# Moving three small head-mean products later in TensorE's order (eight-core encoder trunk)

## The diff under test

The product of head 0 moves from behind the third `values` tile of head 1 to behind the first `mix` tile of the next pair. That of head 1 moves from behind the second of these `mix` tiles to behind the third. That of head 3 moves from behind the first 8 products of the first output job to behind 16 products, those of two jobs. ScalarE and VectorE take up their parts for heads 0 and 1 at the same places. Head 2 stays where it is. Since head 1's sums are now formed before head 0's are read, odd heads write to the second buffer `sums_last`, which only head 3 used.

```diff
-    values = [("v", h, m) for h in range(2) for m in range(DV_T)]
-    values.insert(DV_T + 3, ("head_mean", 0))
-    jobs += values
+    jobs += [("v", h, m) for h in range(2) for m in range(DV_T)]
     mixes = [("mix", 1, t) for t in range(KT)]
-    mixes.insert(2, ("head_mean", 1))
+    mixes.insert(3, ("head_mean", 1))
+    mixes.insert(1, ("head_mean", 0))
...
+        def head_sums(h):
+            return (sums, sums_last)[h % 2]
...
-                pe.matmul(ps[:, b, 0:2 * WIN], average[:], halves((sums_last if h == RET_HEADS - 1 else sums)[:]),
+                pe.matmul(ps[:, b, 0:2 * WIN], average[:], halves(head_sums(h)[:]),
                           start=True, stop=True).then_inc(bank_full[b], 1)
...
             for h in range(2):
                 for m in range(DV_T):
                     values(h, m)
-                    if (h, m) == (1, 2):
-                        head_mean(0)
             for t in range(KT):
                 mix(1, t)
-                if t == 1:
-                    head_mean(1)
+                if t % 2 == 0 and t < 3:
+                    head_mean(t // 2)
...
-                   between={KT: lambda: head_mean(RET_HEADS - 1)})
+                   between={2 * KT: lambda: head_mean(RET_HEADS - 1)})
...
-                    dv.tensor_tensor(sums[:, 0, :], pairs[:, 0, :], pairs[:, 1, :], ALU.add).then_inc(o_stat, 1)
+                    dv.tensor_tensor(head_sums(h)[:, 0, :], pairs[:, 0, :], pairs[:, 1, :], ALU.add).then_inc(o_stat, 1)
...
-                    dv.tensor_tensor(sums[:, 1, :], osq[:, 0, :], osq[:, 1, :], ALU.add).then_inc(o_stat, 1)
+                    dv.tensor_tensor(head_sums(h)[:, 1, :], osq[:, 0, :], osq[:, 1, :], ALU.add).then_inc(o_stat, 1)
...
             for t in range(KT):
                 mixes(1, t)
-                if t == 1:
+                if t == 0:
+                    head_mean(0)
+                if t == 2:
                     head_normed(0)
                     head_mean(1)
```

More of the change, by code:

```diff
@@ L1264, in _ @@
                     value(h, m)
-                    if (h, m) == (1, 2):
-                        head_moments_of(0)
             for t in range(KT):
                 mixes(1, t)
-                if t == 1:
-                    head_moments_of(1)
+                if t % 2 == 0 and t < 3:
+                    head_moments_of(t // 2)
             for h in range(2, 4):
```

## The program it belongs to

```python
def head_layer_norm(o, g):
    mu = jnp.mean(o, -1, keepdims=True)
    var = jnp.mean(jnp.square(o - mu), -1, keepdims=True)
    y = (o - mu) * lax.rsqrt(var + LN_EPS)
    return y.reshape(o.shape[:-2] + (-1,)) * g

def retention_mixer(x, w_in, gn_g, w_out):
    ...
    o = (o_intra + o_cross.transpose(1, 0, 2, 3, 4)).reshape(B, S, RET_HEADS, RET_DV)
    y = jax.nn.silu(g) * head_layer_norm(o, gn_g)
    return y.astype(x.dtype) @ w_out
```

## Where the time went without the edit

| what | before |
|---|---|
| median of 3 runs | 688.89 us (687.26 to 690.12) |
| the profiled execution: its own time / span | 686.38 us / 684.6 us |
| spans of cores 0 to 7 | 679.6, 680.9, 678.2, 680.9, 677.7, 679.9, 684.6, 677.8 us |
| granted TensorE clock, mean, cores 0 to 7 | 0.999, 0.997, 0.997, 0.999, 0.999, 0.997, 0.993, 0.997 |
| TensorE (PE) busy | 656.3 us, 96% |
| VectorE (DVE) busy | 469.3 us, 69% |
| ScalarE (ACT) busy | 340.9 us, 50% |
| chain that ended last | PE 84%, DVE 6%, DMA 3%, ACT 2%, issue 2% |

### Its profile

One profiled execution on the slowest core, in us unless ns is written; L12 is line 12 of the kernel. 1 busy time (PEld: TensorE's weight loads), 2 busy tenths in 40 slices (PEclk: granted clock), 3 DMA queues, 4 the chain that ended last, 5 costly groups with the idle time before them and its releaser, 6 DMA issues.

```text
span 684.6 us, 10258 instructions; the slowest of 8 cores (677.7 to 684.6 us)
## 1 busy us (share of the span) xinstructions
PE 656.3 (96%) x3868; PEld 604.3 (88%) x3868; DVE 469.3 (69%) x710; ACT 340.9 (50%) x540; POOL 60.7 (9%) x76
## 2 busy tenths in 40 slices
PE   3999999999999899999999999999998888999997
PEld 2888888999999899989999999999998776888876
DVE  4564442788627876634578888666476888989887
ACT  4422221366525544303367665555255678777664
POOL 0065462500001000000200000000000000000000
PEclk9999999999999999999999999999999999999999
DMA  7854336288714744546974576767656985799980
GB/s 217 278 163 148 105 115 110 70 239 236 224 63 119 248 154 141 215 165 228 311 287 159 185 242 220 239 222 232 229 205 214 353 295 175 257 311 345 329 283 32
DMA packets 40497, 143.21 MB, mean 209 GB/s; under 512 B 4800, under 2 KB 5616, under 8 KB 40448
## 3 DMA queue, kind: packets, MB, share of 16 engines
q1 hardware_dynamic: 38160, 135.55, 60.3%
q0 software_dynamic: 2288, 7.00, 4.2%
HBM read 141.22 MB, written 1.31 MB: 208 GB/s over the span
## 4 chain that ended last, share of the span: by engine, by line
PE 84%; DVE 6%; DMA 3%; ACT 2%; issue 2%; POOL 1%; SPq 0%; DVEq 0%; ACTq 0%
PE ps L705 20%; PE ps L680 11%; PE ps L709 9%; PE ps L722 5%; PE ps L725 5%; PE ps L726 5%; PE ps L787 4%; PE ps L791 4%; PE ps L792 4%; PE ps L830 3%; PE ps L834 3%; PE ps L833 3%; DVE wl L1534 2%; DMA raw<-in_w_k 1%; DMA raw<-in_x_tok 1%
## 5 line engine op out<-in xcount | busy, mean ns | idle before, releaser
L1534 DVE TENSOR_TENSOR wl<-raw,wh 128x1024 fp32r<-128x1024 f32 x117 | 144.6, 1248 | 34.9 <-ACT wh L1163 34.1
L1163 ACT ACTIVATE wh<-raw 128x1024 fp32r<-128x1024 f32 x117 | 122.3, 1055 | 86.4 <-PE ps L705 69.7
L705 PE MATMUL ps<-xw,wh 128*128 128x384 f32 x376 | 108.2, 360 | 1.2 <-DVE wl L1534 1.2
L709 PE MATMUL ps<-xw,wl 128*128 128x192 f32 x376 | 94.2, 251 | 0.0
L705 PEld LDWEIGHTS ps<-xw,wh 128*128 128x128 f32 x376 | 70.5, 188 | 1.6 <-issue 1.4
L709 PEld LDWEIGHTS ps<-xw,wl 128*128 128x128 f32 x376 | 71.8, 191 | 0.2
L705 PE MATMUL ps<-h,wh 128*128 128x384 f32 x216 | 62.4, 361 | 0.0
L787 PE MATMUL ps<-xs,wh 128*128 128x512 f32 x128 | 51.9, 406 | 10.7 <-DVE xs L1555 10.5
L709 PE MATMUL ps<-h,wl 128*128 128x192 f32 x216 | 54.5, 252 | 0.0
L791 PE MATMUL ps<-xs,wh 128*128 128x512 f32 x128 | 51.4, 402 | 0.0
L792 PE MATMUL ps<-xs,wl 128*128 128x512 f32 x128 | 51.3, 401 | 0.0
(11 more groups left out here) (344 smaller groups left out, 1532.2 us busy)
## 6 DMA issues: line engine op xcount, KB each, us to landing
raw<-in_down SPq DMA_DIRECT2D x41, 512.0 KB, 4.7
raw<-in_up SPq DMA_DIRECT2D x35, 512.0 KB, 5.3
raw<-in_w_g SPq DMA_DIRECT2D x16, 512.0 KB, 4.7
raw<-in_x_tok SPq DMA_DIRECT2D x16, 512.0 KB, 4.8
raw<-in_w_v SPq DMA_DIRECT2D x16, 512.0 KB, 4.4
raw_window<-in_up SPq DMA_DIRECT2D x9, 512.0 KB, 5.2
raw_window<-in_down SPq DMA_DIRECT2D x9, 512.0 KB, 9.0
raw<-in_w_q SPq DMA_DIRECT2D x8, 512.0 KB, 5.2
```

What stands on the lines that cost most here:

```text
L705: first = pe.matmul(ps[:, b, 0:2 * WIN], wh[s][:, w], x, start=k == 0, stop=False)
L709: mm = pe.matmul(ps[:, b, WIN:2 * WIN], wl[s][:, w], x[:, 0], start=False, stop=k == chunks * KT - 1)
L1163: act.activation(wh[slot][:], raw[r][:], ACT.Copy).then_inc(raw_hi, 1)
L1534: dv.tensor_tensor(lo, src, hi.bitcast(F32), ALU.subtract).then_inc(raw_lo, 1)
```

## Timing with the edit

Run time went down by 1.0%.

| what | before | after |
|---|---|---|
| median of 22 runs each | 688.77 us | 680.38 us |
| ratio, after to before | | 0.9898, 95% interval 0.9878 to 0.9918 |
| profiled execution: its own time / span | 686.38 / 684.6 us | 686.92 / 685.1 us |
| TensorE busy, slowest core of each profile | 656.3 us | 660.1 us |
| median core / slowest core, medians over executions | 681.4 / 685.4 us | 676.5 / 678.5 us |

The ratio compares fast executions alone, those in which no die was disturbed. It is worth 7.0 us of 688 (5.6 to 8.4). The last row comes from 16 executions of the kernel before, run beside the experiments, and 20 of the kernel after.

A forecast was written before the change was run, and what follows sets the result against it. The prediction took TensorE's ordered list to bound the kernel. Waits and clock losses summed to 7.4 us on the slowest core, cut to 5.5 us off the median: 683.4 us, range 680.8 to 686.9.

The forecast's parts named there:

- Waits removed: At heads 0 and 3 TensorE's waits of 1.93 and 2.38 us go, covered by over 6 us and eight more products.
- The lowered clock behind the waits: Behind head 0's wait the clock at 0.55 cost about 1.7 us; behind head 3's, at 0.88, about 1.4 us.
- The discount: Over the cores, the slowest core's 7.4 us is cut to 5.5 us off the median; most showed no lowered clock.
- undiscounted sum: Slowest core, waits and clock at heads 0 and 3: 1.9 + 1.7 + 2.4 + 1.4 = 7.4 us.
- clock term at head 0: Behind head 0's wait the clock was granted at 0.55 for 3.8 us, costing about 1.7 us.
- No new wait: Behind head 3's mean, 9.8 us of products cover the 6.6 us until y, so no new wait opens.

## Afterwards

### Why the prediction had the direction and the mechanism right, and the gain somewhat too small

**The main cause.** TensorE stood still in front of two small products whose sums were not ready, and it no longer does. With head 3's product alone put back behind 8 output products a wait of 2.38 us returned on all eight cores and the kernel took 0.44% longer than with the whole change (0.9942 against 0.9898 of the time before), about 3.0 us. With the products of heads 0 and 1 alone put back, waits of 0.5 to 1.9 us returned on six cores and it took 0.31% longer, about 2.1 us. These two make 5.1 of the 7.0 us that the change gained. Read from the other end, the kernel with only heads 0 and 1 moved gained 0.58% and that with only head 3 moved gained 0.71%, 8.9 us in sum. The 7.0 us lie between the two readings. The intervals are wide: combined from those of the ratios, an estimate, the 3.0 us carry 1.6 us to either side and the 2.1 us carry 1.8 us, so whether the two moves help or hinder each other stays open. Both of these kernels also kept the second buffer for the sums of odd heads, which no run had alone. In two traces of the kernel before VectorE stands idle ahead of no write to the shared buffer, so no wait is seen there that the second one could remove.

**Waits removed: right.** The forecast was that a values tile and a mix tile would cover head 0's wait and that eight more output products (2.8 us) would cover head 3's 2.38 us. After the change no mean product has idle time before it on any core.

**The lowered clock behind the waits: right in kind, and in size at head 3.** The forecast put 1.7 us on it at head 0 and 1.4 us at head 3. With head 3's wait in place, six of eight cores ran at a granted clock of 0.91 over the next 19 us, and the stretch from head 3's mean to the MLP's statistics took 43.0 to 43.4 us there against 41.3 and 41.4 us on the other two: 1.6 to 2.1 us. When ten identity products filled that wait, and the mean product started at the same time, all eight cores stayed at 1.00. Over all compared executions of these two kernels, 13 of 40 cores had a mean clock of 0.995 or less with the wait idle and 1 of 32 with it filled. So it is the standing still that lowers the clock, not the place of the product. In this kernel's time the clock's own share could not be resolved: 0.9931 with the wait filled against 0.9942 with it idle, with overlapping intervals. At head 0 the clock was not tested in the same way. It was lowered there on 4 of 16 cores in two traces of the kernel before, behind waits of 1.91 to 4.41 us, and on none of eight with heads 0 and 1 put back, where the waits reached 1.86 us.

The traces agree: behind head 3's wait a run of 32 instructions took 7.04 us on one core and 5.36 us on another, and in the kernel after one core shows a granted clock of 0.50, the lower level itself, from 331 to 341 us.

**The discount: the step that was mis-sized.** The sum for the profiled core was 1.9 + 1.7 + 2.4 + 1.4 = 7.4 us, and the forecast cut it to 5.5 us on the ground that most cores showed no lowered clock and that the next slowest, at 680.9 us, would gain only the waits, 2 to 4.3 us. That treats the slow core of one execution as an exception. It is the rule: in all 23 compared executions of the kernel before whose cores were recorded, at least one of the eight cores had a mean clock of 0.995 or less, and it need not be the same core. After the change this was so in 4 of 20. Even in the trace that the forecast rested on, one of the two cores at 680.9 us had a lowered clock behind head 3, 0.91 over 19 us. The median core went from 681.4 to 676.5 us, 4.9 us, more than the 2 to 4.3 us that the forecast gave a core without a lowered clock. The slowest core used to end about 4 us behind the median core and now ends 1.9 us behind it (medians). The metric is the slowest of eight, so it takes the worst draw each time. The wait at head 0 also reached 4.41 us on one core of another execution, where the profile that the forecast rested on had 1.93 us: it grows with the lateness of a token chunk. The measured 7.0 us (5.6 to 8.4) stand near the undiscounted sum. That sum is one core's in one execution, and its clock term at head 0 was not tested, so part of the closeness may be luck.

**A third place with a lowered clock, which the change leaves alone.** Between 520 and 540 us every kernel shows stretches of 10 us at a granted clock of mostly 0.83: on four of eight cores in the trace before and on three of eight after. One such stretch costs a core 0.0025 of its mean clock, so a mean of 0.995 or less marks a core that was struck about twice. The change removed two of the three places, which is why such cores became rare.

**No new wait: right where it was looked for, missed elsewhere.** Behind head 3's product the `y` parts were ready in time, and VectorE's moved round trips held up no mix tile. But four of eight cores now wait 0.3 to 2.0 us for the MLP's first weights, with the transfers at a share of 1.00 on the core with the longest wait. That core then ran at 0.50 of the clock for 10 us, which cost about 5 us, and that made the profiled execution 686.92 us. None of 16 cores in two traces of the kernel before had this wait, nor any of eight with head 3's product put back; two and three of eight had it with that wait filled and with heads 0 and 1 put back. Why it comes was not tested. That TensorE simply gets there earlier is not enough, since the two cores that got there first after the change had no such wait.

### What to carry to other kernels

On an engine that works in order, put a small product whose input has a long way through other engines behind enough independent work, and count that work in instructions of the trace: here 16 more matmul instructions, 2.8 us, against a wait of 2.4 us. A wait of about 2 us on TensorE can cost another 1.7 us or so through the clock, and here some core of the eight had paid it about twice in every one of 23 executions, so price a change by the worst core over executions and not by the typical one. If the product can't be moved, dummy products in the wait keep the clock, though they save none of the wait itself, and here their effect on the kernel's time was too small to resolve (0.9931 against 0.9942).

### What the runs showed of the hardware that was not expected

- The same idle time did not have the same effect. After an idle time of 2.38 us at head 3 the clock fell on 12 of 24 cores in three traces and stayed at 1.00 on the others; at head 0 1.9 us of idle time was followed by a lowered clock on some cores and not on others.
- Idle pieces of 1.29 and 0.67 us, within 2.6 us, were followed by a clock of 0.50 over 10 us on one core, the longest such stretch in these traces, although another core with two such waits, 1.2 us in all, kept 1.00.
- The arrival of one 512 KB chunk differed by 4.5 us between two cores of one execution, each counted from its own start, with the same program on both. The figure is a lower bound, since the earlier core did not stand idle for the chunk.
